# Moving two thirds of an input projection, its near units and its gate units into the recurrent stage of a one-layer hybrid decoder, and that stage ahead of attention

## The chip, the cores and the metric

The kernel runs as one program on the eight cores of one Trainium2 chip. Each core has TensorE (PE in the profile, its weight loads PEld), VectorE (DVE), ScalarE (ACT), GpSimd (POOL) and SyncE (SP), which issues most DMAs here. The metric is device microseconds of the slowest core. Each core computes its own share of tokens; the cores do not wait for each other in the stages of interest. Cores 0 to 3 are one die, 4 to 7 the other.

## What is computed

One inference step of one decoder layer, for a prompt of 1024 tokens and eight samples of 4 tokens. Width 1024, inner width of both feed-forward nets 2816. In the words of the reference:

```python
h = h + 0.5 * _rmsnorm(f, lw["ffn1_post_g"])              # f: SwiGLU of the pre-normed h
u = _rmsnorm(h, lw["mix_pre_g"])
c_q, c_kv, k_pe, rw, gates = jnp.split(u @ lw["w_in"], IN_SPLITS, axis=-1)
...
mix = jax.nn.sigmoid(g_a) * o_a + jax.nn.sigmoid(g_b) * o_b
h = h + _rmsnorm(mix @ lw["w_out"], lw["mix_post_g"])
```

`c_q`, `c_kv` and `k_pe` feed latent attention (8 heads, causal over the prompt, paged over 8192 cached positions for the samples), which gives `o_a`. `rw` (1792 columns) feeds an RWKV-7 recurrence of 8 heads of 64, which gives `o_b`: per token the state S becomes S·w + (S·a)bᵀ + v·kᵀ. `gates` are 2048 columns, needed only for the core's own tokens and only when the two halves are merged. A second SwiGLU net and a gated embedding follow. All outputs are float32.

A core works on 1032 token columns: 1024 prompt tokens ending at its own 128, 4 sample tokens and padding. Everything that a later token may need of earlier ones (keys, recurrent state) is computed by each core itself; only the last 132 columns (128 own and 4 sample tokens) go through attention queries, gates and tail.

## The kernel before

The 1032 columns are three token blocks of 344. A weight matrix is cut into units of 128 output channels, 512 KB, of eight 128x128 chunks. For full precision at the fast matmul form, weights and activations are each split into a high and a low half (ACT rounds the high one, DVE subtracts), and `mm3` (L95 to L100) issues three matmuls for a chunk and block: hi·hi, lo·hi, hi·lo. So a full unit is 3 blocks x 8 chunks x 3 = 72 matmuls of 344 columns. Work for the last 132 to 134 columns alone is done in float32 without a split.

The program is a row of phases; inside each, every engine has its own in-order list, tied by semaphores:

1. `ffn_phase` (L590): the first feed-forward net over the three blocks. Its end is `Handover` (L276): DVE, ACT and POOL finish the residual and the norm and write u for the input projection, block by block.
2. `InputTail` (L500), inside the same phase. `NextUnits` (L407) splits weights; 12 full units run over the three blocks, 8 near units (`NearUnits`, L450, matmul at L496) over 134 columns. Units of `rw` are stored to the DRAM tensor `proj`, those of c_kv, k_pe and c_q stay in SBUF.
3. `mla_projection_phase`, `prompt_attention_phase`, `sample_attention_phase` (L1129 to L1870): attention. The last one also loads the recurrence's first inputs (`RwkvInputs`, L1880) and mixes them on POOL and ACT.
4. `rwkv_phase` (L2132) over tiles of 128 tokens: the sample tile first, then eight prompt tiles. `RwkvSchedule` (L1989) writes out the order of jobs by hand as one list that all engines follow: `prep` of tile i+1, `solve` of tile i (products of the tile's tokens and a triangular solve by doubling, L2704 to L2755) and `chain` of tile i-1 (state in, row, u, new state; L2764 to L2808) are merged into a step. 16 gate units (L2644), 8 chunks each, are laid one chunk at a time between these jobs (`add_gates`); ACT copies each to the SBUF tile `gates` (L2391). The weights come through `WeightStream` (L2813), a ring of 12 tiles on SP, whose later loads are the tail's.
5. `tail_phase` (L2869): gates' sigmoid (L3005), merge (L2933), W_out, the second net (L2971, L2958), embedding; 92 weight tiles through the ring.

PSUM has eight banks; the recurrence has four fixed ones (row, u, state, gate) and four in turn. At a phase's start the constants of the recurrence are copied into compact tiles by DVE and POOL.

Of the kernel before, what the change touches and what calls it, by code (L numbers as in the profile page):

```python
# [7 lines left out]
F32 = mybir.dt.float32  # L8
# [35 lines left out]
N_IN = 20  # L44

KEPT_FULL = [U_CKV, U_CKV + 1, U_KPE]
FULL_UNITS = KEPT_FULL + [U_RW + u for u in (4, 5, 6, 7, 8, 9, 10, 11, 12)]
KEPT_NEAR = [U_CQ, U_CQ + 1, U_CQ + 2]
NEAR_UNITS = KEPT_NEAR + [U_RW + u for u in (0, 1, 2, 3, 13)]
IN_ORDER = FULL_UNITS + NEAR_UNITS  # L50

N_MASKS = 8
# [145 lines left out]
class WideBuffers:  # L198


    def __init__(self, nc, ctx, name):
# [5 lines left out]
        self.rb = sb("rb", [P, T])  # L207
# [56 lines left out]
def act_hi(act, x, g, hi, c, hi_ready):  # L264

    act.activation(hi[:, c, :], x[:, c, :], ACT.Copy, scale=g[:, c:c + 1]).then_inc(hi_ready, 1)


def dve_lo(dve, x, g, hi, lo, c, hi_ready, lo_ready):

    dve.wait_ge(hi_ready, c + 1)
    dve.scalar_tensor_tensor(out=lo[:, c, :], in0=x[:, c, :], scalar=g[:, c:c + 1], in1=hi[:, c, :],  # L272
                             op0=ALU.mult, op1=ALU.subtract).then_inc(lo_ready, 1)


class Handover:  # L276
# [8 lines left out]
    def __init__(self, nc, ctx, name, env, x, buf, u_hi, u_lo, g_next, old, g_col, coef, res, h_out, stored):  # L285
        self.env, self.x, self.u_hi, self.u_lo, self.g_next = env, x, u_hi, u_lo, g_next
# [106 lines left out]
    def act_hi(self, act, m):  # L393
        d, t = self.place(m)
        act.wait_ge(self.old_added, m + 1)
        act.activation(self.u_hi[:, d, t], self.x[:, d, t], ACT.Copy, scale=self.g_next[:, d:d + 1])\
# [3 lines left out]
    def dve_lo(self, dve, m):  # L400
        d, t = self.place(m)
        dve.wait_ge(self.hi_ready, m + 1)
        dve.scalar_tensor_tensor(out=self.u_lo[:, d, t], in0=self.x[:, d, t], scalar=self.g_next[:, d:d + 1],
                                 in1=self.u_hi[:, d, t], op0=ALU.mult, op1=ALU.subtract).then_inc(self.lo_ready, 1)


class NextUnits:  # L407
# [4 lines left out]
    def __init__(self, nc, ctx, name, src, raw, w_hi, w_lo, loaded, hi_done, lo_done, down_tile):  # L412
        self.src, self.raw, self.hi, self.lo = src, raw, w_hi, w_lo
# [5 lines left out]

    def load(self, sp, i):  # L420
        if i > 0:
            sp.wait_ge(self.lo_done, self.before - 2 if i == 1 else self.before if i == 2 else self.before + i - 2)
        sp.dma_start(self.raw[:, self.RAW[i % 3], 0:KC * P], self.src(i)).then_inc(self.loaded[self.RAW[i % 3]], 16)

    def split_hi(self, act, i):
# [5 lines left out]
        elif i >= 4:  # L431
            act.wait_ge(self.used, i + 1)
# [2899 lines left out]
```

## Time and profile before

| | us |
|---|---|
| runs | 1733.05, 1838.87, 1734.18; median 1734.18 |
| profiled execution | 1727.33, of it the span of its slowest core 1725.5 |
| spans of the eight cores | 1707.4 to 1725.5 |
| mean granted TensorE clock, core by core | 0.911 to 0.920 of full speed |
| TensorE busy | 1593.0 (92%) |
| DVE, ACT, POOL busy | 665.4, 389.0, 103.5 |

| stretch of core 0 | what it is |
|---|---|
| 0 to 793 | first feed-forward net |
| 793 to 960 | end of the handover, input projection |
| 960 to 1136 | attention: projection (to 1024), prompt (to 1079), sample |
| 1136 to 1515 | recurrence with gates |
| 1515 to 1725 | tail |

A busy share tells how long an engine had an instruction in it, not how fast it went: TensorE's granted clock, given with each stretch as a share of full speed, says that. It has two levels here, 1.2 and 2.4 GHz, so a mean of 0.73 is a mix of them. A row of the windows view has the stretch, its length, five busy times with counts of instructions, the clock, the share of time in which the DMA engines were busy, and GB/s. A row of a group has its busy time, the mean of one instruction in ns, and the idle time of its engine just before them with what ended it.

### The profile page before, as it was taken

How to read it: one execution, taken by the hardware profiler on the slowest of the kernel's cores; microseconds unless marked ns; L12 is line 12 of the kernel's file. 1: busy time of each engine (PE TensorE's matmuls, PEld its weight loads, DVE VectorE, ACT ScalarE, POOL GpSimd, SP SyncE). 2: the span in 40 equal slices, each digit the busy share in tenths (PEclk: the TensorE clock that was granted, in tenths of full speed). 3: DMA queues.
4: the chain of work that ended last, by engine and by line, in shares of the span. 5: the costliest groups of instructions: out<-in, count | busy, mean ns of one | idle time of the engine just before them, and what ended most of it. 6: DMA issues, size and time to landing. Idle time of an engine off the chain costs nothing. (4 is left out here: it accounts for less than half of the span.)

```text
span 1725.5 us, 37555 instructions; the slowest of 8 cores (1707.4 to 1725.5 us)
## 1 busy us (share of the span) xinstructions
PE 1593.0 (92%) x17068; PEld 1468.8 (85%) x17068; DVE 665.4 (39%) x1172; ACT 389.0 (23%) x695; POOL 103.5 (6%) x110
## 2 busy tenths in 40 slices
PE   7999999999999999998999887957998989879996
PEld 5899999999999999986999646736777777779995
DVE  3334525535335345269421333535433444221003
ACT  5211111111111111126200133433323322121003
POOL 0000000000000000005100013211001011000000
PEclk9999999999999999999999889956667678789998
DMA  5211111111112111213222506440111100165880
GB/s 152 73 38 37 50 62 37 49 33 66 37 38 70 42 38 49 75 61 81 80 91 83 142 15 218 106 150 27 40 40 40 40 28 28 45 212 198 292 291 13
DMA packets 60142, 140.92 MB, mean 82 GB/s; under 512 B 14728, under 2 KB 29232, under 8 KB 59696
## 3 DMA queue, kind: packets, MB, share of 16 engines
q1 hardware_dynamic: 57680, 129.09, 23.5%
q0 software_dynamic: 2304, 9.44, 1.7%
q8 instruction: 135, 2.21, 0.5%
q14 instruction: 23, 0.19, 0.0%
HBM read 131.85 MB, written 6.64 MB: 80 GB/s over the span
## 5 line engine op out<-in xcount | busy, mean ns | idle before, releaser
L98 PE MATMUL f_psg<-f_u_hi,f_w_hi 128*128 128x344 f32 x672 | 219.5, 327 | 19.5 <-DVE f_u_lo L272 12.3
L98 PE MATMUL f_psu<-f_u_hi,f_w_hi 128*128 128x344 f32 x672 | 216.3, 322 | 0.0
L100 PE MATMUL f_psg<-f_u_hi,f_w_lo 128*128 128x344 f32 x672 | 216.1, 322 | 0.0
L99 PE MATMUL f_psg<-f_u_lo,f_w_hi 128*128 128x344 f32 x672 | 216.1, 322 | 0.0
L99 PE MATMUL f_psu<-f_u_lo,f_w_hi 128*128 128x344 f32 x672 | 216.0, 321 | 0.0
L100 PE MATMUL f_psu<-f_u_hi,f_w_lo 128*128 128x344 f32 x672 | 216.0, 321 | 0.0
L98 PE MATMUL f_psd<-f_hid_hi,f_w_hi 128*128 128x344 f32 x528 | 171.1, 324 | 2.2 <-DVE f_w_lo L738 1.5
L99 PE MATMUL f_psd<-f_hid_lo,f_w_hi 128*128 128x344 f32 x528 | 169.2, 320 | 0.0
L100 PE MATMUL f_psd<-f_hid_hi,f_w_lo 128*128 128x344 f32 x528 | 169.2, 320 | 0.0
L722 ACT ACTIVATE f_w_hi<-f_raw 128x1024 fp32r<-128x1024 f32 x65 | 67.6, 1054 | 395.7 <-PE f_psg L100 146.1
L98 PEld LDWEIGHTS f_psg<-f_u_hi,f_w_hi 128*128 128x128 f32 x672 | 127.3, 189 | 29.6 <-issue 16.0
L907 DVE TENSOR_TENSOR c_x<-c_x,f_psd 128x344 f32<-128x344 f32 x240 | 122.7, 512 | 63.8 <-PE f_psd L100 63.2
L726 DVE TENSOR_TENSOR f_w_lo<-f_raw,f_w_hi 128x1024 fp32r<-128x1024 f32 x55 | 66.5, 1224 | 178.8 <-ACT f_w_hi L722 178.8
L99 PEld LDWEIGHTS f_psg<-f_u_lo,f_w_hi 128*128 128x128 f32 x672 | 127.5, 190 | 0.2
L98 PEld LDWEIGHTS f_psu<-f_u_hi,f_w_hi 128*128 128x128 f32 x672 | 127.2, 189 | 0.5 <-issue 0.5
L100 PEld LDWEIGHTS f_psg<-f_u_hi,f_w_lo 128*128 128x128 f32 x672 | 127.5, 190 | 0.0
L100 PEld LDWEIGHTS f_psu<-f_u_hi,f_w_lo 128*128 128x128 f32 x672 | 127.5, 190 | 0.0
L99 PEld LDWEIGHTS f_psu<-f_u_lo,f_w_hi 128*128 128x128 f32 x672 | 127.3, 189 | 0.0
L98 PEld LDWEIGHTS f_psd<-f_hid_hi,f_w_hi 128*128 128x128 f32 x528 | 99.3, 188 | 6.7 <-DVE c_x L907 2.2
L99 PEld LDWEIGHTS f_psd<-f_hid_lo,f_w_hi 128*128 128x128 f32 x528 | 99.5, 189 | 0.2
L100 PEld LDWEIGHTS f_psd<-f_hid_hi,f_w_lo 128*128 128x128 f32 x528 | 99.3, 188 | 0.0
L2971 PE MATMUL tl_psw<-tl_u,ws_raw 128*128 128x132 f32 x704 | 84.4, 279 | 2.8 <-DVE tl_u L3078 2.8
(415 smaller groups left out, 2224.2 us busy)
## 6 DMA issues: line engine op xcount, KB each, us to landing
ws_raw<-in_tail_units SPq DMA_DIRECT2D x92, 512.0 KB, 5.0
f_raw<-in_ffn_gu SPq DMA_DIRECT2D x44, 512.0 KB, 4.4
f_raw<-in_ffn_d SPq DMA_DIRECT2D x22, 512.0 KB, 4.3
ws_raw<-in_w_in_units SPq DMA_DIRECT2D x16, 512.0 KB, 9.7
f_raw<-in_w_in_units SPq DMA_DIRECT2D x12, 512.0 KB, 4.2
proj<-c_x SPq DMA_DIRECT2D x9, 516.0 KB, 2.9
c_x<-in_x SPq DMA_DIRECT2D x8, 516.0 KB, 10.3
c_old<-in_x SPq DMA_DIRECT2D x12, 344.0 KB, 3.6
```

What stands on the lines that cost most here:

```text
L98: pe.matmul(out, w_hi, x_hi, start=start, stop=False)
L99: pe.matmul(out, w_hi, x_lo, start=False, stop=False)
L100: return pe.matmul(out, w_lo, x_hi, start=False, stop=stop)
L722: act.activation(w_hi[:, slot, :], raw[:, slot, :], ACT.Copy).then_inc(hi_done, 1)
L726: dve.tensor_tensor(w_lo[:, u % 3, :], raw[:, u % 3, :], w_hi[:, u % 3, :], ALU.subtract).then_inc(lo_done, 1)
L907: dve.tensor_tensor(a, a, ps_d[:, n % 2, 0:TB], ALU.add).then_inc(added, 1)
L2971: mm = pe.matmul(ps_w[:, 2 * (n % 2) + a, 0:W], stream.block(unit, c), u[:, c, :], start=c == 0, stop=c == KC - 1)
```

## The change

- **Order of phases.** Feed-forward net, recurrence, attention projection, prompt attention, sample attention, tail.
- **Input tail.** `FirstUnits` runs the 12 full units over block 0 only, 24 matmuls each, in four PSUM banks. SP issues 19 loads of the recurrence's constants there, in place of the copies by DVE and POOL, and the recurrence's first tiles.
- **Fill.** `FillUnits` holds 48 units: the 12 over block 1 and block 2 (24 split units of 24 matmuls), 8 near units, 16 gate units. Their jobs (`f_mm`, `f_hi`, `f_lo`, `f_out`, `f_load`, `f_store`) stand in the recurrence's list, by the table `SHARES`: how many units are done by the end of each of its twelve steps. u of the later blocks stays in SBUF for it (`later`). All units share one PSUM bank, weights have three raw and two split slots. Results go to `proj` or to a DRAM tensor for gates; what attention needs is loaded back (`made`, `cq`).
- **Recurrence.** The sample tile is seventh, not first (`ORDER`). Two slots instead of three for loaded tiles and two instead of four for the solve's products; differences for v and k are made in place. Mixing of the small inputs moves from sample attention into its jobs.
- **Tail.** The ring of weights is first filled at the end of sample attention; gates are loaded from DRAM before the sigmoid.

```diff
+    def evac(self, dve, n):
+        dve.wait_ge(self.units.used, n + 1)
+        if n == 0:
+            dve.wait_ge(self.hand.rb_ready[1], 1)
+            dve.wait_ge(self.hand.sq_ready[1], KC)
+        wait(dve, self.out_stored[n % 3], 16 * (n // 3))
+        dve.tensor_tensor(self.hand.x[:, n % 3, 0:TB], self.banks[n % 4][:, 0:TB], self.hand.rb[:, 0:TB], ALU.mult)\
+            .then_inc(self.unit_out, 1)
+
+    def store(self, sp, n):
+        sp.wait_ge(self.unit_out, n + 1)
+        sp.dma_start(self.proj[FIRST_UNITS[n], :, 0:TB], self.hand.x[:, n % 3, 0:TB])\
+            .then_inc(self.out_stored[n % 3], 16)
+
+    def pe_unit(self, pe, n, after):
+        self.units.ready(pe, n)
+        if n < 4:
...
+        units, fill, early, hand = self.units, self.fill, self.early, self.hand
+        for n in (0, 1):
+            self.store(sp, n)
+        units.load(sp, 9)
+        for n in (2, 3):
+            self.store(sp, n)
+        units.load(sp, 10)
+        self.store(sp, 4)
+        units.load(sp, 11)
+        sp.wait_ge(hand.stored, 16 * hand.STORES)
+        sp.wait_ge(hand.lo_ready, hand.POS)
+        sp.wait_ge(hand.sq_ready[1], hand.POS)
+        early.load_consts(sp, *self.early_consts)
+        self.store(sp, 5)
+        units.lo_reached(sp, 9)
+        fill.load(sp, 0)
+        self.store(sp, 6)
+        units.lo_reached(sp, 10)
+        fill.load(sp, 1)
+        self.store(sp, 7)
+        self.store(sp, 8)
+        units.lo_reached(sp, 11)
+        fill.load(sp, 2)
+        self.store(sp, 9)
+        fill.stores_landed(sp, 8)
+        early.load_group(sp, 1)
+        for no in (1, 2):
+            early.load_tile(sp, no, no - 1)
+        for n in (10, 11):
+            self.store(sp, n)
+
+    def act_splits(self, act):
...
+class FillUnits:
...
+        rw = [U_RW + 12] + [U_RW + NPAIR + k for k in range(2 * NPAIR)]
+        self.units = [(k, 1) for k in rw] + [(k, 2) for k in rw] + [(U_RW + k, 0) for k in (0, 1, 2, 3, 13)]
+        self.units += [(k, b) for b in (1, 2) for k in (U_CKV, U_CKV + 1, U_KPE)] + [(U_CQ + k, 0) for k in range(3)]
+        self.units += [(U_GATE + k, 0) for k in range(N_GATE)]
+        self.n = len(self.units)
...
+    def load(self, sp, n):
+        if n >= 3:
+            if self.split[n - 3]:
+                sp.wait_ge(self.lo_done, 2 * self.splits[n - 3])
+            else:
+                sp.wait_ge(self.used, n - 2)
+        sp.dma_start(self.raw[:, self.RAW[n % 3], :], self.w_units[self.units[n][0]]).then_inc(self.loaded[n % 3], 16)
...
+    def hi(self, act, n, half):
+        if half == 0:
+            self.landed(act, n)
+            wait(act, self.used, self.split_free(n))
+        of = self.HALVES[half]
+        act.activation(self.halves(n, 0)[:, of], self.raw[:, self.RAW[n % 3], of], ACT.Copy).then_inc(self.hi_done, 1)
...
+    def lo(self, dve, n, half):
+        dve.wait_ge(self.hi_done, 2 * (self.splits[n] - 1) + half + 1)
+        of = self.HALVES[half]
+        dve.tensor_tensor(self.halves(n, 1)[:, of], self.raw[:, self.RAW[n % 3], of], self.halves(n, 0)[:, of],
+                          ALU.subtract).then_inc(self.lo_done, 1)
+
+    def mm(self, pe, bank, n, c):
+        unit, b = self.units[n]
+        if c == 0:
+            if self.split[n]:
+                pe.wait_ge(self.lo_done, 2 * self.splits[n])
+            else:
+                self.landed(pe, n)
+                pe.wait_ge(self.near_ready, 2)
+            wait(pe, self.out_done, n)
+        w = slice(c * P, (c + 1) * P)
+        if self.split[n]:
+            mm = mm3(pe, bank[:, 0:TB], self.halves(n, 0)[:, w], self.halves(n, 1)[:, w], self.u.block(0, c, b),
+                     self.u.block(1, c, b), c == 0, c == KC - 1)
+        else:
+            x = self.near_u[:, c, 2:] if unit in range(U_GATE, U_GATE + N_GATE) else self.near_u[:, c, :]
+            mm = pe.matmul(bank[:, 0:x.shape[1]], self.raw[:, self.RAW[n % 3], w], x, start=c == 0, stop=c == KC - 1)
+        if c == KC - 1:
+            mm.then_inc(self.used, 1)
...
+    def out(self, eng, bank, n):
+
+        out, stored, turn = self.slot(n)
+        eng.wait_ge(self.used, n + 1)
+        eng.wait_ge(stored, 16 * turn)
+        b = self.units[n][1]
+        if b:
+            ins = eng.tensor_tensor(out, bank[:, 0:TB], self.rb[:, token_block(b)], ALU.mult)
+        else:
+            ins = eng.activation(out, bank[:, 0:self.width(n)], ACT.Copy)
...
-    ROW_BANK, U_BANK, STATE_BANK, GATE_BANK = range(4)
-
-    def __init__(self):
-        self.jobs = []
+    ROW_BANK, U_BANK, STATE_BANK, FILL_BANK = range(4)
+
+    ORDER = [1, 2, 3, 4, 5, 6, 0, 7, 8]
+    S = ORDER.index(0)
+
...
+    SHARES = (4, 10.5, 13, 16, 19.5, 25, 27.5, 30, 36, 42, 47, 48)
+
+    def add_fill(self, steps):
+
+        done, waiting = 0.0, []
+        for i, step in enumerate(steps):
+            upto = self.SHARES[i]
+            work = []
+            while done < upto:
+                n = int(done)
+                part = min(upto, n + 1)
+                chunks = range(round((done - n) * KC), round((part - n) * KC))
+                work += [(n, c) for c in chunks]
+                done = part
+            kinds = ("off", "grow", "row", "u", "state", "y")
+            places = [m for m, job in enumerate(step) if job[0] in kinds]
+            if len(places) < 6:
+                places = [m for m, job in enumerate(step) if job[0] in self.BY_ACT + self.BY_DVE]
+            cost = [self.FILL_TIME[self.fill.split[n]] for n, _ in work]
+            total, sofar, at = sum(cost), 0.0, {}
+            for x, w in zip(cost, work):
+                at.setdefault(places[int(sofar / total * len(places))], []).append(w)
+                sofar += x
+            for m, job in enumerate(step):
+                if m in at:
+                    self.jobs += waiting
+                    waiting = []
+                    for n, c in at[m]:
+                        if c == 0:
+                            self.jobs += waiting
+                            waiting = []
+                        self.jobs.append(("f_mm", n, c))
+                        if n + 1 < self.fill.n and n > 0 and self.fill.split[n + 1] and c in (0, 1, 3, 4):
+                            self.jobs.append((("f_hi", "f_lo")[c > 2], n + 1, c % 3))
+                        if c == KC - 1:
+                            waiting = [("f_out", n, 0)]
+                self.jobs.append(job)
...
         def _(act):
+            act.wait_ge(gates_in, 16)
             act.activation(gates[:, :, :, :], gates[:, :, :, :], ACT.Sigmoid).then_inc(gates_sig, 1)
...
+            split.close()
+            made = sb("made", [P, 3 * T + 3 * W], front, side="right")
+            cq = made[:, 3 * T:].rearrange("p (c t) -> p c t", c=3)
+            made = made[:, 0:3 * T].rearrange("p (c t) -> p c t", c=3)
+            rwkv_phase(nc, env, early, fill, a["state"], made, cq, made_in, ob, o["shift"], o["wkv_prompt"],
+                       o["wkv_sample"])
+
...
+            mla_projection_phase(nc, env, q_t, k_t, v, q_lat, q_pe, g_q, g_kv, made, cq, made_in, a["uq"], a["uk"],
+                                 a["uk_t"], a["uv"], (a["cos_sin"], a["rot"]), o["ckv"], o["kpe"], new_rows,
+                                 new_cols)
+            front.close()
+            sample = SamplePages(nc, ctx, kept, env, q_lat, q_pe, a["cache"], a["table"], a["row_number"],
+                                 new_rows, new_cols, a["new_mask"])
+            prompt_attention_phase(nc, env, q_t, k_t, v, a["causal"], oa, sample)
+            stream = WeightStream(nc, kept, a["tail_units"])
+            sample_attention_phase(nc, env, sample, stream, v, q_lat, a["same_query"], a["uv"], oa)
+        tail_phase(nc, env, stream, oa, ob, h1, gates_dram, a["pemb"], g, o["y"])
```

On TensorE, in the middle of the recurrence, before. `rw_xx`, `rw_prod_b`, `rw_step` are of the solve, `rw_tok_v` and `rw_s` of the chain, `c_near_u` with `ws_raw` is a gate chunk (each row that reads 128x132 is one chunk):

```order
5837 L2644 MATMUL rw_ps<-c_near_u,ws_raw 128x132
5838 L2732 MATMUL rw_ps<-rw_xt,rw_step 32x16 x32
5839 L2692 MATMUL rw_ps<-c_ident,rw_bt 64x64 x16
5840 L2644 MATMUL rw_ps<-c_near_u,ws_raw 128x132
5841 L2724 MATMUL rw_ps<-rw_xx,rw_prod_b 32x16 x32
5842 L2800 MATMUL rw_ps<-rw_tok_v,rw_tok_k 64x64 x8
5843 L2644 MATMUL rw_ps<-c_near_u,ws_raw 128x132
```

One gate chunk stands between two groups. On TensorE in the changed kernel, in a prompt tile's step (`c_later` with `c_w` is a fill chunk of a split unit):

```order
5370 L90 MATMUL rw_ps<-c_later,c_w 128x344
5371 L91 MATMUL rw_ps<-c_later,c_w 128x344
5372 L92 MATMUL rw_ps<-c_later,c_w 128x344
5373 L2918 MATMUL rw_ps<-rw_xx,rw_prod_b 32x16 x32
5374 L90 MATMUL rw_ps<-c_later,c_w 128x344
5375 L91 MATMUL rw_ps<-c_later,c_w 128x344
5376 L92 MATMUL rw_ps<-c_later,c_w 128x344
5377 L2926 MATMUL rw_ps<-rw_xt,rw_step 32x16 x32
```

Three matmuls of 344 columns stand between two groups of the solve; in the first tile's steps it is fifteen or eighteen. On SP, at the end of the changed input tail:

```order
66 L1909 DMA c_x<-in_masks 32x5x32
67 L1909 DMA c_x<-in_ident 32x32
68 L491 DMA proj<-c_x 128x344
69 L1979 DMA c_raw<-in_w_in_units 128x1024
70 L491 DMA proj<-c_x 128x344
71 L1979 DMA c_raw<-in_w_in_units 128x1024
72 L491 DMA proj<-c_x 128x344 x2
73 L1979 DMA c_raw<-in_w_in_units 128x1024
```

The last two of the 19 loads of constants stand ahead of store 5 (68) and of the fill's first three weight loads (69, 71, 73).

## Rows read from the trace of the kernel before

**Rows 1.** Windows, core 0: us; busy PE, PEld, DVE, ACT, POOL; clock, DMA share, GB/s

```profile
0.00:793.00 793.00, 773.65 (x4874) 757.98 (x4874) 344.28 (x515) 155.62 (x177) 7.11 (x12) 1.00 0.17 56
793.00:946.00 153.00, 148.58 (x948) 141.68 (x949) 59.17 (x74) 31.76 (x61) 25.72 (x19) 0.99 0.28 88
...
1136.00:1171.00 35.00, 15.61 (x206) 11.43 (x206) 19.64 (x74) 15.44 (x43) 9.89 (x17) 0.50 0.61 200
1171.00:1512.00 341.00, 306.75 (x8304) 259.06 (x8304) 132.48 (x295) 91.69 (x198) 31.13 (x24) 0.73 0.12 35
```

**Rows 2.** Short windows, same columns; the last row is core 5

```profile
1350.00:1375.00 25.00, 23.32 (x543) 20.00 (x537) 9.19 (x21) 4.96 (x11) 0.00 (x0) 0.50 0.15 45
1450.00:1475.00 25.00, 22.36 (x782) 19.96 (x783) 8.76 (x18) 4.00 (x9) 4.38 (x4) 0.93 0.15 46
...
800.00:825.00 25.00, 21.64 (x131) 17.01 (x131) 24.90 (x35) 15.89 (x35) 16.90 (x13) 0.93 0.32 82
1100.00:1125.00 25.00, 22.80 (x302) 15.10 (x300) 12.81 (x33) 10.02 (x27) 0.00 (x0) 0.99 0.15 40
1575.00:1675.00 100.00, 100.00 (x892) 100.00 (x891) 5.53 (x19) 5.04 (x18) 0.00 (x0) 1.00 0.87 293
...
825.00:850.00 25.00, 24.65 (x159) 23.47 (x160) 12.04 (x18) 6.46 (x12) 5.86 (x3) 1.00 0.28 71
```

**Rows 3.** Timeline of TensorE in the recurrent stage: start us, us, what

```profile
1222.44 0.49 PE L2644 MATMUL rw_ps<-c_near_u,ws_raw 128*128 128x132 f32 x2
1222.86 0.73 PE L2724 MATMUL rw_ps<-rw_xx,rw_prod_b 32*32 32x16 f32 x64
...
1235.07 0.81 PE L2644 MATMUL rw_ps<-c_near_u,ws_raw 128*128 128x132 f32 x2
1235.81 1.05 PE L2724 MATMUL rw_ps<-rw_xx,rw_prod_b 32*32 32x16 f32 x64
```

**Rows 4.** Groups of TensorE in the recurrent stage: busy us, mean ns, idle before

```profile
L2644 PE MATMUL rw_ps<-c_near_u,ws_raw 128*128 128x132 f32 x256 | 81.4, 410 | 5.0 <-ACT c_gates L2391 4.8 <-issue 0.2
...
L2724 PE MATMUL rw_ps<-rw_xx,rw_prod_b 32*32 32x16 f32 x2048 | 28.0, 191 | 5.4 <-issue 3.9 <-DVE rw_xx L2556 1.5
L2704 PE MATMUL rw_ps<-rw_at,rw_bt 64*64 64x64 f32 x256 | 15.6, 312 | 10.3 <-DVE rw_bt L2540 10.3
```

**Rows 5.** The chain of waits in the tail: start us, us, what

```profile
1514.69 17.39 PE tl_psw L2933 x128
...
1571.76 3.60 PE tl_psw L2971 x32
```

**Rows 6.** Groups of TensorE in the input projection, 793 to 967

```profile
L98 PE MATMUL f_psg<-f_u_hi,f_w_hi 128*128 128x344 f32 x144 | 48.4, 336 | 4.7 <-DVE f_u_lo L403 4.5
...
L496 PE MATMUL f_psg<-f1y_u,f1y_raw 128*128 128x134 f32 x64 | 8.0, 277 | 0.0
```

**Rows 7.** Groups of DVE in the whole span

```profile
L383 DVE SCALAR_TENSOR_TENSOR c_x<-c_x,f1h_gain,n_rb 128x344 f32<-128x344 f32 x24 | 24.9, 1038 | 0.0
...
L439 DVE TENSOR_TENSOR f_w_lo<-f_raw,f_w_hi 128x1024 fp32r<-128x1024 f32 x12 | 15.9, 1323 | 0.0
...
L553 DVE TENSOR_TENSOR c_x<-f_psg,n_rb 128x344 f32<-128x344 f32 x3 | 1.5, 506 | 2.1 <-ACT n_rb L376 2.1
```

**Rows 8.** Timeline of SP's queue at loads of constants

```profile
1086.02 0.60 SPq L1944 DMA_DIRECT2D ri_lora<-in_rwkv_a_up  x1
...
1088.13 0.43 SPq L1946 DMA_DIRECT2D ri_par<-in_params  x1
```

**Rows 9.** The page's DMA issues: KB each, us to landing

```profile
f_raw<-in_w_in_units SPq DMA_DIRECT2D x12, 512.0 KB, 4.2
```

**Rows 10.** Groups of ACT in the whole span

```profile
L433 ACT ACTIVATE f_w_hi<-f_raw 128x1024 fp32r<-128x1024 f32 x12 | 12.5, 1054 | 56.2 <-PE f_psu L100 30.8 <-PE f_psg L100 25.3
...
L2391 ACT ACTIVATE c_gates<-rw_ps 128x132 f32<-128x132 f32 x16 | 4.4, 273 | 19.7 <-PE rw_ps L2644 19.7
...
L3005 ACT ACTIVATE c_gates<-c_gates 128x2112 f32<-128x2112 f32 x1 | 2.0, 1964 | 0.0
```

More of the change, by code:

```diff
@@ L594, in ffn_phase @@
+def ffn_phase(nc, env, name, constants, x, g_col, wgu, wd, buf, x_src, later, raw, w_later, then):
     NS = NF // 2
@@ L997, in _ @@
                 hand.pool_add(pool, m)
-            near.pool_join(pool, hand)
+            tail.pool_join(pool)
         @block.tensor
@@ L1615, in _ @@
                 sp.dma_start(dst, src).then_inc(consts_in, 16)
-            early.sp_loads(sp)
+            for n in range(NG):
+                group_landed(sp, n)
+            for n in range(RING_UNITS):
+                stream.load(sp, n)
         @block.gpsimd
@@ new lines, in tiles, with smp, own, size @@
+    @property
+    def tiles(self):
+        return [t for t in range(self.TILES) if t != self.S]
+    @classmethod
+    def smp(cls, t):
+        return t == cls.S
+    @classmethod
+    def own(cls, t):
+        return t in (cls.S, cls.TILES - 1)
+    @classmethod
+    def size(cls, t):
+        return DEC_SEQ if cls.smp(t) else P
+    @classmethod
+    def block(cls, t):
+        return DEC_SEQ if cls.smp(t) else CHUNK
+    @classmethod
+    def blocks(cls, t):
+        return 1 if cls.smp(t) else 2
@@ L2295, in _ @@
             sp.wait_ge(s_stored, 32)
+            sp.wait_ge(early.last_out, 16)
+            fill.stores_landed(sp, fill.before + fill.n - 1)
         @program.gpsimd
@@ L2351, in _ @@
                 m = NPAIR * size(t)
-                if kind == "sq":
+                if kind == "f_hi":
+                    fill.hi(act, t, a)
+                elif kind == "f_out" and not fill.split[t]:
+                    fill.out(act, ps[:, plan.FILL_BANK, :], t)
+                elif kind == "tanh":
+                    act.wait_ge(w_mixed, sum(plan.first(q) for q in range(t + 1)))
+                    x = raw_w(t)[2][0:64, :]
+                    act.activation(x, x, ACT.Tanh).then_inc(w_tanh, 1)
+                elif kind == "sigg":
+                    act.wait_ge(g_mixed, 2)
+                    act.activation(lg, lg, ACT.Sigmoid).then_inc(g_done, 1)
+                elif kind == "sq":
                     act.wait_ge(kk_done, t + 1)
@@ L2654, in _ @@
                 if kind == "wa":
[L2655 to L2657 removed]
+                    pe.wait_ge(consts_in, N_CONSTS)
+                    pe.wait_ge(w_tanh, sum(plan.first(q) for q in range(t + 1)))
+                    n = size(t) * len(plan.tiles_in(t))
                     for h in range(2):
```

1105 lines of the change are left out of this document (549 added, 556 removed).

## The prediction

> **What bounds the kernel now.** I read the stages first [rows 1]. From 0 to 793 us (first FFN) and from 793 to 946 (input projection) TensorE is busy 97 to 98% of the time at a granted clock of 1.00 and 0.99. The recurrent stage, 1136 to 1512, looks similar by busy time, 306.75 of 341 us, but its clock is 0.73. That is the first thing to see: a busy engine at three quarters of its speed. The short windows [rows 2] show how: at 1350 to 1375 TensorE is busy 23.32 of 25 us with the clock at 0.50, the 1.2 GHz level, and at 1450 to 1475 it has 0.93, mostly the 2.4 GHz level. Where 344-column matmuls stand back to back it is 0.99 or 1.00.
>
> The same instructions at both levels stand in [rows 3]: a group of 64 small products (L2724) takes 0.73 us at 1222.86 and 1.05 at 1235.81, a gate pair (L2644) 0.49 and 0.81. From start to start the gate pair is 0.42 and 0.74 us (1222.44 to 1222.86; 1235.07 to 1235.81), a ratio of 1.76.
>
> The groups of that stage [rows 4] show what it does: 256 gate instructions for 81.4 us (mean 410 ns) and many hundreds of tiny ones (L2724: 2048, mean 191; L2704: 256, mean 312). The idle in front of them is short and named: DVE rw_bt 10.3 us, ACT c_gates 4.8. So the stage is bound by TensorE in a slow state. Of its 376 us to 1512 it is busy 322, idle 54; 19 of those lie in 1136 to 1171, where the first tile is prepared (15.61 of 35 busy) [rows 1].
>
> The tail, 1514.69 on, is TensorE from one weight tile to the next [rows 5]; at 1575 to 1675 its clock is 1.00 and DMA 0.87 busy [rows 2].
>
> **The change, part by part.** *First FFN, 0 to 793:* the same matmuls; the two copies of u for later blocks are issued as separate instructions per chunk beside a full TensorE. 0 us.
>
> *Input projection.* Before it takes 793 to 960, 167 us: 864 matmuls of 344 columns (six groups of 144, 320 ns each, two in flight) and 128 near instructions [rows 6]. Twelve units of 72 in about 134 us are 11.2 us a unit, 0.155 us from start to start. After, block 0 alone is left: 12 x 24 x 0.155 = 44.8 us of TensorE. But DVE is 24.90 of 25 us busy at 800 to 825 with the norm's handover (L383 takes 24.9 us in all) [rows 2, 7]. The first evacuation waits for that work, which stays, so I put it at 826 us; four banks let units 0 to 3 run ahead, the remaining eight take 8 x 3.73 = 30 us, to 856. Then SP: 19 loads of constants now stand in its queue in front of store 5 and of the first three weight loads of the fill. Issues of such constants cost 0.43 to 0.60 us each [rows 8], so 8 to 12 us; a unit's weights then need 4.2 us to land [rows 9], and the first split 2.4 (L433 1.05, L439 1.32) [rows 7, 10]: 856 + 10 + 7 = 873. I end the stage there: 80 us instead of 167, **−87**. Bounds: 70 (SP hidden wholly) and 95 (every load late by a ring turn).
>
> *Recurrent stage.* Before: 1136.4 to 1514.65, 378 us. At full clock its work is: TensorE's own time splits into about 135 us at the high level and 174 at the low one (my split of 309 us by the clock of each stretch; mean 0.72 agrees with [rows 1]), so 135 + 174/1.76 = 234 us, of which gates 51 and the rest 183. The other 378 - 309 = 69 us are idle, or pipelines running empty. After, the same 183 plus the fill: 24 split units of 24 matmuls, 24 x 3.73 = 89.6 us; 8 near and 16 gate units of 8 chunks, 192 chunks. A chunk costs 0.225 us when dense (16 chunks in 3.60 us, L2971 [rows 5]) and 0.42 when it stands alone [rows 3]; the order has both, I take 0.30: 58 us. Ends: 43 and 80. Sum 330 us, 316 to 352.
>
> The clock: I take it near 1.00. In the order, three to eighteen 344-column matmuls now stand between many of the small groups of the recurrence, in every step; before, one pair of 132 columns did. Between the rows at 1.00 (dense 344) and at 0.50 to 0.73 (small groups and pairs) the mixture has no row of its own; the two stages of such matmuls have 1.00 and 0.99 [rows 1], and the window at 800 to 825, where they are busy only 21.64 of 25 us, still has 0.93 [rows 2]. At the high level nearly throughout, the stage's TensorE takes 330.
>
> Idle: of the old 69 us the fill covers the first tile's start (19) and some of the chain's waits (10), against one new wait. All fill units share one PSUM bank, so a unit's first chunk waits for the evacuation of the unit before: DVE 0.51 us (L553) [rows 7], ACT 0.27 for gates (L2391) [rows 10], plus the way there and back. In 24 of 47 places these units stand next to each other, so 24 x 0.6 = 15 us. Queued behind that chunk is the recurrence itself. DVE gets 48 half splits at 0.66 (half of L439's 1.32) and 24 evacuations, 44 us on 132 in 341; ACT 48 half copies of 0.53 (half of L433) and 24 of 0.27, 32 us on 92 [rows 1, 7, 10]: neither is full, though both stand in front of chain steps now and then. I keep 40 old and 15 new: 55 us. Stage: 330 + 55 = **385**, +7 us. Bounds at full clock 345 (316 and 29) and 420 (352 and 68). Loads of 512 KB, 45 in 385 us, are 61 GB/s beside the 293 the tail moves [rows 2].
>
> *Attention, 960 to 1136:* 176.4 us, the same matmuls. Rwkv's own loads and mixes, beside it on SP, POOL and ACT, leave it; the weight ring starts filling there. 0.
>
> *Tail.* 211 us. The ring's first twelve tiles are loaded by SP at the end of sample attention, when DMA share falls to 0.15 [rows 2], 36 us before that phase ends in the trace of before: 12 x 512 KB at 293 GB/s need 21, hidden. New: gates come from memory (1.08 MB), then the sigmoid, 1.96 us [rows 10], and the merge (17.39 us of matmuls) waits for it only at its first products; **+4**. Without that cover it would be 6.
>
> *Sum:* 793 + 80 + 385 + 176.4 + 215 = 1649 us of span, against 1725.5. The profiled execution took 1727.33, 1.8 over its span, and lies 6.9 under the median of 1734.18: 1649 + 1.8 + 6.9 = **1658**.
>
> With core 0 at 1.00 in the whole first FFN [rows 1] and core 5, on the other die, at 1.00 at 825 to 850 [rows 2], while all eight run dense matmuls, density by itself takes no clock away here; a clock that it does take away is part of rival (c). Beside this stands a rule of the Trainium skill, TensorE: Matmul & The Clock Gate, Seeing it yourself, that speaks against the change: it warns of a peak-current limiter that takes a die to 13/16 of the clock once three of its cores run dense matmuls. By it the stage's 330 us would be up to 406 and the kernel, by an estimate from that page, about 1734; the trace does not agree with it.
>
> **Rivals.**
> (a) *Slower: the clock keeps its old pattern.* If what lowers it is the many small groups, as at 1350 (23.32 busy, clock 0.50), the fill is executed at both levels too, and its lone chunks at the single price. Place: the recurrent stage. 183 + 90 + 80 = 353 us at full clock, by the old ratio 309/234 = 1.32 gives 466, with 62 idle 528: 1649 + 143 = 1792, on the median's scale 1801, +3.8%. It decides from a stage of 496 us on, where the total is 2% up; under 461 there is still a gain. For: matmuls of 132 columns in between did not hold the clock. Against: those came one pair at a time, the new ones are 2.6 times as wide and come three or more together.
> (b) *The couplings eat half of it.* The one fill bank, two tile slots instead of three, and splits in front of DVE's and ACT's chain steps: 40 steps of the chain that each come 1.1 us later (a split and an evacuation ahead of them, 0.66 + 0.51): 44 us more than forecast, stage 429, total 1693 + 8.7 = 1702. For: DVE's rw_bt already costs 10.3 us of idle [rows 4]. Against: DVE and ACT stay under 55%.
> (c) *The clock is up for a part only,* mean near 0.86, midway between 0.73 and 1.00: 330/0.86 + 55 = 439, about 1712. For: the window at 800 to 825 has 0.93 only. Against: it is the lowest of such matmuls.
> (d) *Fill costs less than it says:* idle almost vanishes, chunks dense; stage 340, 1613. For: the old idle is mostly waits that other work can fill. Against: the order is fixed beforehand, it doesn't adapt.
> That the move is not made can be excluded: the order shows all 576 fill matmuls inside the stage.
>
> **How the numbers follow.** Forecast (stage 345 to 420; 1618 to 1693) 0.60; (d) 0.06; (b) 0.13; (c) 0.12, 0.02 of it by density; (a) 0.09. Two per cent, what a measurement of this kernel can tell from no change, is 1699.5. Of (b) half falls below it, 0.06, of (c) a third, 0.04. Faster 0.60 + 0.06 + 0.06 + 0.04 = 0.76; slower (a) 0.09; same 0.15. The range takes in (d) and most of (b) and (c): 1612 to 1720.
>
> **What would show it.** PEclk at 0.95 or more in the slices of the new stage (clock step); L2724's counterpart at a mean near 0.73 us a group; the stage from about 873 to 1258; idle in front of the fill's first chunks, released by DVE's or ACT's evacuation, near 15 us; the merge starting within 5 us of the tail. Wrong would be: clock 0.75, or PE waits on DVE in the recurrence over 60 us, or an end of the input stage later than 890.

## The result and the profile after

The changed kernel takes 1759.96 us (median of 4 runs, 1754.79 to 1798.18) against 1736.95 for the kernel before (now 4 runs). The ratio is 1.0113 with a 95% interval of 1.0064 to 1.0163: slower by about 1%, clear of 1 but less than the two per cent that the prediction took as its least difference. The ratio leaves out executions in which the cores of one die, at a lower granted clock, take over 1% longer than the other's, two of the four here. Forecast was 1658, a gain of 4.6%, in a range of 1612 to 1720. Both the number and the sign were wrong.

The profiled execution took 1755.82 us. Its slowest core is core 1 (span 1754.0), while core 0 has 1718.5, less than the 1725.5 it had before: the cores now differ by 38 us, where they differed by 18. The windows view (columns as in [rows 1]) by stage, core 0 and then core 1:

```profile
793.00:866.00 73.00, 57.52 (x349) 50.30 (x348) 49.11 (x68) 29.04 (x57) 25.09 (x19) 0.91 0.59 157
866.00:1326.00 460.00, 393.04 (x9214) 336.48 (x9214) 190.71 (x430) 141.22 (x303) 46.12 (x56) 0.90 0.27 80
1326.00:1506.00 180.00, 150.16 (x1054) 100.94 (x1055) 72.19 (x138) 62.27 (x121) 20.66 (x28) 0.86 0.34 118
1506.00:1718.00 212.00, 186.93 (x1552) 185.00 (x1551) 33.72 (x70) 32.48 (x98) 0.00 (x0) 0.93 0.62 210
...
868.00:1351.00 483.00, 409.63 (x9214) 350.31 (x9214) 190.01 (x430) 141.31 (x303) 46.15 (x58) 0.86 0.27 77
1351.00:1541.00 190.00, 154.83 (x1053) 104.30 (x1053) 72.15 (x138) 62.06 (x121) 20.67 (x28) 0.83 0.33 111
```

And the recurrent stage of core 7, the longest:

```profile
866.00:1362.00 496.00, 426.29 (x9214) 365.51 (x9214) 190.34 (x430) 141.26 (x302) 46.22 (x58) 0.83 0.26 75
```

The recurrent stage of the kernel before on core 0, cut the same way, from its first matmul to its last (in [rows 1] it lies in two rows):

```profile
1143.00:1510.00 367.00, 322.17 (x8510) 270.48 (x8510) 148.63 (x351) 105.66 (x238) 37.66 (x33) 0.71 0.16 49
```

Three things can be seen. The last matmul ahead of the moved stages comes some 100 us earlier (961 became 858 on core 0, 958 became 859 on core 1). The recurrent stage went from 367 us to 460 on core 0, 483 on core 1 and 496 on core 7. Attention, from the last matmul ahead of it to its own last, went from 174 to 178 (core 0) and from 172 to 189 (core 1). On core 1, -99 us in the projection, +117 in the recurrence with its lead-in, +17 in attention and -1 at and in the tail make the +34 of its span. So the miss lies in the recurrent stage. There the clock did rise, from 0.71 to between 0.83 and 0.90, but not to 1.

What TensorE waits for there (waits view, core 1: total us, times, longest):

```profile
PE rw_ps L90 <- DVE c_x L2036: 25.8, 21, 3.1
PE rw_ps L2897 <- DVE rw_bt L2743: 15.5, 6, 6.5
PE rw_ps L2017 <- ACT c_x L2038: 10.1, 18, 1.0
PE rw_ps L90 <- PEq L73: 9.3, 1, 9.3
...
PE rw_ps L2017 <- DVE c_x L2036: 1.2, 2, 0.7
```

L90 and L2017 are the first matmuls of fill chunks, L2036 and L2038 the evacuations of fill units, so 37.1 us of idle are the fill's single bank, the wait for the evacuation of the unit before. L2897 is the next tile's first product, which had 10.3 us [rows 4]. PEq is TensorE's own sequencer, at the start of the phase.

To split the stage, I summed the trace: each matmul counts from its start to the next one's start; a gap of over 30 ns after its end counts as idle. In us, by what the matmul belongs to and the clock at its start (near and gate chunks are the fill's float32 units, split chunks the units of block 1 and 2):

| | products of the recurrence, high / low level | near and gate chunks | split chunks | idle | stage |
|---|---|---|---|---|---|
| before, core 0 | 104.9 / 143.6 | 29.4 / 43.9 | - | 44.5 | 366.3 |
| after, core 0 | 160.4 / 49.7 | 54.0 / 6.3 | 96.3 / 26.0 | 66.9 | 459.5 |
| after, core 1 | 146.9 / 72.5 | 47.0 / 18.8 | 94.0 / 29.8 | 73.0 | 482.1 |
| after, core 7 | 136.8 / 88.6 | 39.0 / 33.1 | 88.2 / 40.1 | 69.7 | 495.5 |

The same products took 248.5 us before and 210 to 225 after: the clock gave back 24 to 38 us. The fill took 183 to 200 where gates had taken 73. Idle grew by 22 to 29. The forecast's 378 us for this stage before were cut wider: they hold 7 us ahead of the first matmul and 4 behind the last.

### The profile page after: what moved, and what is told of

It reads as the page before. It is cut to its first block and busy times, and to the rows that moved or that the text cites. A ratio compares the mean times of both kernels' runs of the same rounds, so it can differ in the third digit from the quotient of the medians.

```text
span 1754.0 us, 37899 instructions; the slowest of 8 cores (1715.9 to 1754.0 us)
## 1 busy us (share of the span) xinstructions
PE 1581.7 (90%) x17068; PEld 1446.4 (82%) x17068; DVE 695.2 (40%) x1235; ACT 426.2 (24%) x769; POOL 101.7 (6%) x116
## 5 line engine op out<-in xcount | busy, mean ns | idle before, releaser
L90 PE MATMUL f_psg<-c_later,f_w 128*128 128x344 f32 x352 | 112.7, 320 | 0.0
L92 PE MATMUL f_psg<-c_later,f_w 128*128 128x344 f32 x352 | 112.6, 320 | 0.0
L91 PE MATMUL f_psg<-c_later,f_w 128*128 128x344 f32 x352 | 112.5, 320 | 0.0
L90 PE MATMUL rw_ps<-c_later,c_w 128*128 128x344 f32 x192 | 78.1, 407 | 35.5 <-DVE c_x L2036 25.8
L90 PE MATMUL f_psd<-f_hid_hi,f_w 128*128 128x344 f32 x288 | 93.4, 324 | 2.2 <-DVE f_w L725 1.5
L92 PE MATMUL f_psd<-f_hid_hi,f_w 128*128 128x344 f32 x288 | 92.2, 320 | 0.0
L91 PE MATMUL f_psd<-f_hid_lo,f_w 128*128 128x344 f32 x288 | 91.8, 319 | 0.0
L3165 PEld LDWEIGHTS tl_psw<-tl_u,ws_raw 128*128 128x128 f32 x704 | 83.6, 195 | 3.1 <-DVE tl_u L3273 3.1
L2017 PE MATMUL rw_ps<-c_near_u,c_raw 128*128 128x132 f32 (+1 forms) x384 | 69.5, 321 | 12.6 <-ACT c_x L2038 10.1
L90 PE MATMUL f_psd<-f_hid_hi,c_w 128*128 128x344 f32 x240 | 77.5, 323 | 0.0
L90 PEld LDWEIGHTS rw_ps<-c_later,c_w 128*128 128x128 f32 x192 | 39.3, 205 | 45.6 <-issue 41.9
L91 PE MATMUL f_psd<-f_hid_lo,c_w 128*128 128x344 f32 x240 | 76.7, 320 | 0.0
L92 PE MATMUL f_psd<-f_hid_hi,c_w 128*128 128x344 f32 x240 | 76.6, 319 | 0.0
L402 POOL TENSOR_TENSOR c_x<-c_x,c_old 128x344 f32<-128x344 f32 x24 | 29.9, 1245 | 793.5 <-DVE c_x L395 793.5
L2017 PEld LDWEIGHTS rw_ps<-c_near_u,c_raw 128*128 128x128 f32 x384 | 56.1, 214 | 20.6 <-issue 18.0
L90 PE MATMUL f_psg<-f_u,f_w 128*128 128x344 f32 x176 | 57.5, 327 | 16.0 <-DVE c_later L283 13.6
```

The costliest lines, as they stand in the source:

```text
L90: pe.matmul(out, w_hi, x_hi, start=start, stop=False)
L91: pe.matmul(out, w_hi, x_lo, start=False, stop=False)
L92: return pe.matmul(out, w_lo, x_hi, start=False, stop=stop)
L402: pool.tensor_tensor(self.x[:, d, t], self.x[:, d, t], self.old[:, m // 2 % 3, m % 2, :], ALU.add)\
L2017: mm = pe.matmul(bank[:, 0:x.shape[1]], self.raw[:, self.RAW[n % 3], w], x, start=c == 0, stop=c == KC - 1)
L3165: mm = pe.matmul(ps_w[:, 2 * (n % 2) + a, 0:W], stream.block(unit, c), u[:, c, :], start=c == 0, stop=c == KC - 1)
```

## The experiments

Own times and stage lengths are of core 0 unless said, summed as above. The first two kernels and the control for the merged bank were executed once; for the others the time is the median, and the ratios are to the kernel before on the same chip. From one execution of the changed kernel to another a core's span moves by 16 us (core 0) to 33 (core 7), so a difference of some 10 us on one core is not read as an effect.

**Is the fill on the path at all?** In `FillUnits.mm`:

```diff
+        if 0 < c < KC - 1:
+            return
```

> Leaves out six of the eight chunks of every fill unit (their matmuls only; loads, splits, evacuations and stores stay), so three quarters of the fill's TensorE work is gone. In the changed kernel the fill's own time on core 0 is 122 us (split units) + 60 us (near and gate units), of a stage of 460 us. Theory A (the fill simply queues on TensorE: stage = its own time + idle): the stage falls by nearly 137 us less what the clock loses without the wide matmuls (jobs back from 210 towards 248 us), so to about 350 to 370. Theory B (the fill is largely hidden in time TensorE would have lost anyway, to a lower clock or to waits, and the coupling to DVE's and ACT's fill work is what makes the stage long): the stage stays above 410 although the matmuls are gone, with idle over 100 us.

Measured: 1699.87 us, 56 below the changed kernel's profiled execution. The stage:

```profile
870.00:1303.00 433.00, 347.71 (x8494) 291.02 (x8493) 190.30 (x430) 140.31 (x302) 46.17 (x56) 0.65 0.28 85
```

Three quarters of the fill's matmuls gone, the stage is only 26 us shorter on core 0, 59 on core 1. Without the wide matmuls the clock is 0.65 (before: 0.71, with gates). The fill's own time fell by 106 us on core 0 (182.6 to 76.6) and 117 on core 1, but the products rose by 61 and 38, and idle by 18 and 20. Neither theory's numbers were hit: the stage stayed over 410 as B had it, but idle stayed below 100 (85 and 93). The larger part of what the fill pays back is clock. So the fill is on the path, and a half to three quarters of its price is paid back by clock and by covered waits.

**Does interleaving pay?** `SHARES = (48,) * 12`: all fill in the first step.

> All 48 fill units stand in the first step of the stage, before the first tile's solve; the rest of the stage has no fill and no gates. Own time of the fill when dense: 89.6 + 43.2 = 133 us plus 47 bank waits of about 1 us. Theory 'interleaving pays by the clock': the jobs behind run at the old pattern (248 us and 45 idle, as in the kernel before), so the stage is 133 + 45 + 293 = about 470, as long as or longer than the interleaved 460 to 480. Theory 'interleaving costs more than it gives' (split chunks at 0.64 us instead of 0.47, bank waits, clock falling all the same): this kernel is faster than the changed one by 10 to 30 us.

Measured: 1800.48 us, 45 more than the changed kernel. Two windows of core 0, in the fill and behind it:

```profile
875.00:1025.00 150.00, 118.98 (x741) 110.10 (x740) 41.56 (x69) 30.98 (x62) 1.55 (x1) 0.97 0.53 162
1100.00:1375.00 275.00, 218.88 (x6966) 192.93 (x6966) 119.50 (x291) 87.84 (x194) 29.21 (x38) 0.68 0.05 12
```

The stage is 529 us: fill 150, products 263 with a clock of 0.68 behind the fill, idle 115. The first theory holds, and the stage is 59 us longer than its 470: fill, products and idle were each taken too low (133, 248 and some 90). Interleaving pays, by 70 us in the stage on core 0 and 44 on core 1. Standing together, a split unit still waits for its bank and its weights (119 of 150 busy).

**Is the bank the price?** One bank for row and u products, two for the fill, whose units take them in turn:

```diff
-    ROW_BANK, U_BANK, STATE_BANK, FILL_BANK = range(4)
+    ROW_BANK, U_BANK, STATE_BANK, FILL_BANK, FILL_BANKS = 0, 0, 2, 3, (1, 3)
...
-            wait(pe, self.out_done, n)
+            wait(pe, self.out_done, n - 1)
```

> Row and u products share a bank (u waits for row's evacuation anyway), and the fill units alternate between two banks, so a unit's first chunk waits for the unit before the last. The trace of the changed kernel has 37 us of idle of TensorE in front of fill chunks, released by their evacuations (DVE 25.8, ACT 10.1, DVE 1.2). If that coupling is on the path: 37 us go, some of it turns up at the next dependent group; the kernel is 20 to 35 us faster than the changed one, about 1720 to 1735. If it only stands in for waits that the recurrence has anyway (chain latency), the gain is under 10 us and the same idle shows in front of the off and grow groups.

Measured: 1717.24 us in the median of four, ratio to before 0.9815 (0.9761 to 0.9869). In its profiled execution cores 4 to 7 had a third clock level for a part of the time (below), so core 0, of the other die, is read:

```profile
869.00:1283.00 414.00, 376.24 (x9214) 326.70 (x9214) 189.99 (x430) 141.75 (x303) 46.09 (x58) 0.93 0.30 90
```

The stage is 46 us shorter, and 58 on core 1 (482 to 424); the two executions that the ratio counts took 1694.37 and 1707.77 us, 47 to 61 below the changed kernel, more than the 20 to 35 expected. Idle fell from 66.9 to 37.2, and no wait for L2036 or L2038 is left in its list. The other 17 us are own time: products 210.1 to 202.8 (at the low level 49.7 to 29.9), split chunks 122.3 to 113.6. So a gap in front of a fill chunk cost its own length and more than half of that again in own time, most of it by the clock.

**Was it the second bank or the merged one?** The control has only `U_BANK = ROW_BANK`:

> Control for the two-bank kernel: row and u products share a bank, but the fill still has its one bank. If the fill's second bank is what gave the two-bank kernel its 40 to 60 us, this one is like the changed kernel: 1745 to 1765 us, with 30 to 40 us of TensorE idle in front of fill chunks. If sharing the row bank did something by itself, it is under 1735.

Measured: 1759.75 us:

```profile
864.00:1338.00 474.00, 402.27 (x9214) 343.56 (x9214) 190.30 (x430) 141.53 (x303) 46.63 (x58) 0.88 0.26 79
```

Stage 473 (core 0), 489 (core 1); idle 70.9. Merging row and u gains nothing by itself; the second fill bank does it.

**Where should the fill stand?** First, everywhere:

```diff
-            kinds = ("off", "grow", "row", "u", "state", "y")
+            kinds = ("off", "grow", "row", "u", "state", "y", "prodb", "small", "prodk", "turn", "rprod", "sv", "norm")
```

> The fill's chunks may also stand among transposes and products (turn, prodb, small, prodk, rprod, sv, norm), where the changed kernel has none; same shares per step. In the changed kernel the half-clock time lies mostly there (257 of 576 of the L2897 products and 320 of 512 of L2907 at the low level, against 64 of 512 in the solve's first groups). Theory 'the clock falls where no wide matmul stands for some microseconds': mean clock of the stage rises from 0.83 to 0.90 to 0.95 or more, half-clock time of 82 to 162 us mostly goes, the stage is 25 to 45 us shorter and the cores agree better (now 460 to 496). Theory 'spreading thinner only adds switches': the clock stays below 0.90, and with more lone chunks the stage is the same or up to 15 us longer.

Measured: 1771.12 us, ratio 1.0217 (1.0192 to 1.0243), stage 495 (core 0), 505 (core 1):

```profile
868.00:1362.00 494.00, 431.16 (x9214) 359.51 (x9213) 190.08 (x430) 141.31 (x302) 44.53 (x56) 0.85 0.25 75
```

My reading was wrong: the products between transposes run at the low level, but putting fill there lowers the clock, 0.90 to 0.85 on core 0. A clump is a run of fill matmuls with nothing else between; their number rises from 141 to 209 for the same matmuls. The stage is 35 and 22 us longer (495 to 505 on the eight cores), more than the second theory's 15. Then the opposite, fill at off and grow alone, with two banks (here a unit also waits for the unit just before it where one is split and the other is not):

> Two banks, and the fill only at the solve's dependent groups (off, grow), 109 clumps of fill instead of 140; where it stands is exactly where TensorE waits for DVE and ACT between the tiny products. (The kernel that spread the fill into 208 clumps had a clock of 0.82 and 504 us for the stage.) Theory 'the clock needs the wide matmuls dense, where the tiny products are': stage clock 0.93 or more on all cores, stage 400 to 415, total 1665 to 1690 against some 1700 for two banks. Theory 'it needs them everywhere': longer stretches without fill, clock below 0.88, total 1710 or more.

Measured: 1684.0 us, ratio 0.9659 (0.9546 to 0.9773; the kernel before ran at 1729 to 1754 on this chip). Cores 0 and 3:

```profile
865.00:1277.00 412.00, 366.32 (x9214) 323.37 (x9214) 189.78 (x430) 140.90 (x302) 45.00 (x56) 0.94 0.30 90
...
868.00:1278.00 410.00, 371.56 (x9214) 327.51 (x9214) 187.71 (x430) 140.49 (x302) 45.84 (x56) 0.92 0.31 91
```

All cores have 407 to 418 us here. It is the fastest version found; its clock, 0.91 to 0.95 by core, and its stage are near what the first theory said, but two banks alone were already at 413 to 425. Larger clumps at half the places, also with two banks (`places = places[::2]`):

> Two banks, every second place of the fill only: 72 clumps instead of 140, twice as large. A split chunk behind a small group starts its second matmul 232 ns after its first instead of 157, so 68 fewer clumps save about 68 x 0.08 = 5 us on that edge and as much at the other. Theory 'switches and lone chunks are the price of the fill': 5 to 12 us faster than two banks. Theory 'gaps of the chain open instead' (a dependent group has less work in front of it): idle rises from 38 to 60 us or more and the kernel is 10 to 30 us slower than two banks.

Measured: 1695.36 us, ratio 0.9696 (0.9576 to 0.9817):

```profile
868.00:1287.00 419.00, 372.98 (x9214) 333.22 (x9213) 190.06 (x430) 141.62 (x303) 45.38 (x56) 0.91 0.29 88
```

The stage is 419 us on core 0, 431 on core 1. Split chunks fell to 106.5 us from 113.6, idle rose to 45.7 from 37.2, and products at the low level from 29.9 to 47.2. Both mechanisms are there and about cancel: the two kernels can't be told apart (they ran on different chips, and the intervals overlap). And the place without the second bank:

> The changed kernel with the fill only at the solve's dependent groups (off, grow), and its one bank as it was. Together with the two-bank kernels it tells the bank from the place: two banks with this placing had a stage of 407 to 418 us. Theory 'the bank wait is the larger part': idle stays at 60 to 75 us, with 30 us or more released by evacuations in front of fill chunks, the stage is 440 to 470, total 1725 to 1750. Theory 'the place is enough, since it keeps the clock up': stage under 430, total under 1705.

Measured: 1736.12 us, ratio 1.0022 (0.9981 to 1.0063), 1729.81 at the fastest; stage 443 to 468 us, idle 62 to 70, of it 32.8 in front of fill chunks on core 0:

```profile
PE rw_ps L90 <- DVE c_x L2036: 22.2, 19, 2.7
...
PE rw_ps L2017 <- ACT c_x L2038: 8.1, 17, 1.0
PE rw_ps L2017 <- DVE c_x L2036: 2.5, 2, 1.6
```

Against 460 to 496 in the changed kernel the place is worth some 20 us in the mean of the cores, and the bank then (to 407 to 418) some 45. In the other order the bank comes first with some 59 (to 413 to 425), and the place has some 8 left. The bank is the larger part either way.

**Can the first tile's idle take fill?** Share of the first step 7 instead of 4, two banks, off and grow only:

> Two banks, fill at off and grow only, and the first step's share raised from 4 to 7 units, the next ones shifted less and less (7, 12, 14.5, 17.5, 20.5, 25.5, 28, 30.5, 36.5, 42, 47, 48). At 850 to 900 of the two-bank kernel TensorE is busy 33.5 of 50 us, since the first tile is prepared by DVE and ACT. Theory 'that idle can take fill': up to 10 us of it are used and the end comes 5 to 10 us earlier, 1674 to 1680. Theory 'the first step is bound by loads and splits' (4.2 us to land, 2.4 us of split a unit): no gain or 5 us lost, since later steps have less fill and a lower clock.

Measured: 1710.62 us (1699.01 to 1713.81). Cores 0 to 3 of its profile had the third clock level for a part of the time, in the first feed-forward net or the tail, so cores 4 to 7 are read; core 4:

```profile
863.00:1283.00 420.00, 370.59 (x9214) 325.66 (x9214) 189.86 (x430) 141.51 (x303) 45.62 (x58) 0.94 0.30 89
```

The stage is 419 to 436 us against 411 to 418. The first tile's product of `rw_at` and `rw_bt` starts 38.8 to 39.7 us into the stage, where it was 26.9 to 27.8: three more units cost 12 us there, so the early idle doesn't take them. That the rest comes from later steps with less fill, as the second theory has it, is likely but not shown. The times are of another chip than the 1684.0.

**Does the kernel before give time back too?** Each gate matmul three times into the same sum:

```diff
+                    for again in range(3):
+                        mm = pe.matmul(bank[:, 0:W], stream.block(t, a), near_u[:, a, :], start=a == 0 and not again,
+                                       stop=a == KC - 1 and again == 2)
```

> The kernel before, with each gate matmul issued three times into the same sum (so the gates are three times too large): 512 more instructions of 132 columns in the recurrent stage, next to their originals, nothing else moved. At 113 ns each when dense and at the high level they are 58 us of work, at the low level 0.2 each, 102 us. Theory 'dense columns in the stage raise the clock, which gives time back on the recurrence's own products': the stage's clock rises from 0.71 to 0.80 or more, the own time of the products falls from 248 us by 20 or more, and the stage grows by less than 45 us. Theory 'the clock of that stage does not hang on them': it grows by 70 to 100 us at a clock of about 0.7.

Measured, recurrent stage of core 0:

```profile
1141.00:1505.00 364.00, 327.28 (x9022) 284.24 (x9022) 152.77 (x351) 105.92 (x239) 36.14 (x33) 0.90 0.15 47
```

364 us, against 367 without the 512 added instructions. The clock went from 0.71 to 0.90, the products from 248.5 us to 210.1, idle from 44.5 to 36.3, and gates from 73.3 to 116.6: 43 us of added own time and 46 given back. Cores 1, 2 and 4 are 9, 10 and 22 us longer than in the kernel before, the other five within 4. The profiled execution as a whole took 1755.70 us, 28 more than before (a second execution took 1836.78); core 0, which kept to two clock levels, spans 1720.0 (1725.5 before), and the third level stood on cores 2 to 7, outside this stage. Up to this amount dense work in that stage was nearly free; this shows that the clock mechanism of the forecast exists. It also shows its limit: the gates alone can earn the same 38 us that the whole fill earned on core 0.

## Why the prediction was wrong

**The first net, 0 to 793:** right; TensorE is busy 772 us in it after, 774 before.

**Input projection:** right in size. TensorE ends at 855 to 861 (forecast 856), the recurrence's first matmul is at 863 to 870 (forecast 873). The path at the seam was another one than forecast. On core 1 the constants' issues were over at 853.2, ahead of TensorE's end, and the fill's first weights were split by 862.3. TensorE stood idle for 9.3 us, to 868.25: SP issued its last two stores until 866.9, and the next phase starts at 868.2.

**The sum of the recurrent stage** failed, 385 us against 460 to 496 (core 0 to 7), in four terms. Core 0, and core 1 in brackets:
- *Clock*, "I take it near 1.00": it was 0.90 (0.86). Products took 210 (219) us instead of 183; by the table their full-clock value is nearer 187 (104.9 + 143.6/1.76), the rest is clock. Rival (c), with 0.12, had the clock right, 0.86, but with a stage of 439 and 1712 for the kernel it was too cheap as well. The rivals were priced one at a time; the 54 us of (c) and the 44 of (b) together would have made 483.
- *Split chunks*, 24 x 3.73 = 89.6 us: they took 122 (124). A chunk that starts behind a group of the recurrence starts its second matmul 0.26 us after its first, behind a gap it is 0.23, and in a row 0.157 (medians at the high level); about 100 of the 192 chunks start in one of the first two ways. Such edges make 20 (18) of the 33 (34) us, and the 81 (87) of the 576 matmuls that ran at the low level make 13 (16). The price was taken from dense rows alone, although [rows 3] had shown for the 132-column pair that a lone one costs nearly twice a dense one; I had used that for the near and gate chunks, 58 us, which came out at 60 (66).
- *The fill's bank*, "24 x 0.6 = 15 us": 37 us of idle in 43 places on core 0, and in the experiments 46 to 58 us in all, since the gaps take clock too. Where two units stand next to each other the term was right: 26 places, 16.0 us. What it put at nothing are 17 places with a group of the recurrence between the units, 21.2 us. `add_fill` writes a unit's evacuation into the list only at the next clump of fill, so on DVE and ACT it stands behind the recurrence's jobs in between. TensorE of core 1:

```profile
1000.47 0.49 PE L92 MATMUL rw_ps<-c_later,c_w 128*128 128x344 f32 x1
...
1008.21 1.10 PE L2885 MATMUL rw_ps<-c_ident,rw_v 64*64 64x64 f32 x32
1010.99 0.39 PE L90 MATMUL rw_ps<-c_later,c_w 128*128 128x344 f32 x1 [1.69 <-DVE c_x L2036]
```

  The unit's last matmul ends at 1000.96, its evacuation starts on DVE at 1010.34, though DVE was idle for 3.19 us up to 1006.73. No experiment wrote the evacuation earlier with the one bank; whether that would do what the second bank does stays open.
- *Old idle*: 66.9 (73.0) less 37 is 30 (36), where 40 stood: right in size. The smaller number of slots for tiles and products, part of the change and of rival (b), was not varied; with two fill banks the whole idle is 37.2, below the 44.5 of before, so it can't be a large part of the waits.

**Attention**, "0": +4 on core 0, +17 on core 1. The first matmul comes 10 to 12 us after the recurrence's last, where it came 6 after the input projection's. On core 1 ACT and DVE finish the last tile's output until 1354.5, 3.6 us after TensorE's last matmul, SP issues the state's stores until 1354.3, and the next phase starts at 1358.2; from there to its first matmul it is 4.3 us, as before. The rest on core 1 goes with its clock, 0.83, where core 0 has 0.86. Why the same matmuls get a lower clock on one core and not on the other stays open. **Tail**, +4: +1 to +2 in length (212 on core 0), with a merge that starts 7.7 us after the tail's first moment, for the gates' load takes 5.08 us and the sigmoid 1.97; the prediction's sign was 5 us:

```profile
1540.87 5.08 DMA tl_gates<-gates
1545.95 0.02 issue
1545.98 1.97 ACT tl_gates L3200
...
1548.62 11.04 PE tl_psw L3127 x96
```

**The direction.** The fill was to cost +7 us in the stage, since the clock would pay for it. From first to last matmul it cost +93 on core 0 and +103 to +130 on the others, and by the prediction's own figure the move breaks even at a stage of 461. Of the 97 us by which core 1 misses 385, products and split chunks are 70, near and gate chunks 8, idle 18. In the table's figures for before, the forecast had 65 us coming back from the products (248.5 to 183) and 75 of fill going in beyond the old gates (148 for 73.3), nearly a balance. What came back was 24 to 38, and 110 to 128 went in. Even at full clock throughout, some 62 us could come back (248.5 to 187), whatever was added. None of the prediction's signs of being wrong came up (a clock of 0.75, over 60 us of waits on DVE, an input stage ending after 890): the clock was 0.83 to 0.90, the waits on DVE 44 us on core 1. They were set too far out to catch a miss of this size.

With its second bank and its fill at off and grow alone the move pays, 3.4% by the ratio (2.3 to 4.5), or 2.7% from the fastest execution of the kernel before on that chip (1729.41) to its own (1683.12). The idea holds, the schedule of the changed kernel doesn't reach it.

**The rule on the peak current.** Before the result the traces showed levels of 0.5 and 1.0 alone, and so do the profiled executions of both kernels. Some later ones don't. A window of core 4 in the tail of the two-bank kernel:

```profile
1500.00:1625.00 125.00, 125.00 (x925) 125.00 (x925) 5.84 (x20) 5.32 (x19) 0.00 (x0) 0.81 0.77 243
```

Two or four cores had 0.81 at once, for 50 to 340 us in all, in the profiled executions of five of the ten experiments. They were always neighbours in pairs (0 and 1, 2 and 3, 4 and 5, 6 and 7), in one execution 6 and 7 alone. The Trainium skill, TensorE: Matmul & The Clock Gate, Seeing it yourself, names 13/16 for a die under dense load, and these rows agree with the size. They do not agree that it takes the whole die each time, nor that it holds while the load lasts: in the profiled executions of both kernels and of the other five experiments all eight cores run the same matmuls at 1.00. It is no part of the difference between the two kernels' profiled executions; what the longer executions without a kept trace had is not shown.

## What to carry to other kernels

Where TensorE is busy but at the low level of its clock, added dense matmuls are nearly free only up to the own time that the clock can give back: sum the time at the low level first, and compare it with what is to be put in. A filler whose units share one PSUM bank opened gaps here, and they were paid twice, in idle and in clock. Look where each evacuation stands in the evacuating engine's order, and give the filler a second bank, before moving any work. Price filler by rows in which it stands alone between small instructions, and put it where the engine would have waited anyway. Price rivals together as well as singly, where nothing keeps two of them from being true at once.

## What was not expected of the hardware

- Tripling 256 matmuls of 132 columns left the stage at 364 us (367 before): clock 0.71 to 0.90.
- Taking away 30 us of waits (66.9 to 37.2 idle) gave 46 us.
- Spreading the same matmuls over more places lowered the clock from 0.90 to 0.85 on core 0 and from 0.86 to 0.82 on core 1.
- A third level of the clock, 0.81, on one or two pairs of neighbouring cores at once, for up to 309 us on end.
